# Transposes by halves over three banks, head weights with four stationary columns, and changes of order, in a hybrid attention step on eight cores

**Profiler page.** One profiled execution on the slowest core, in us unless ns is written; L12 is line 12 of the kernel. 1 busy time (PEld: TensorE's weight loads), 2 busy tenths in 40 slices (PEclk: granted clock), 3 DMA queues, 4 the chain that ended last, 5 costly groups with the idle time before them and its releaser, 6 DMA issues.

```text
span 286.9 us, 4678 instructions; the slowest of 8 cores (257.7 to 286.9 us)
## 1 busy us (share of the span) xinstructions
PE 261.8 (91%) x1887; PEld 209.1 (73%) x1887; DVE 170.6 (59%) x361; ACT 98.7 (34%) x197; POOL 48.4 (17%) x41
## 2 busy tenths in 40 slices
PE   1629889999999999999999999999979798999996
PEld 0029755554779687688999779978867673989995
DVE  1175476360334999998999158557999885024222
ACT  3474133230536201113131493266423764350000
POOL 0000000000014000000002246028999000001300
PEclk9999798888868888888888888888997997799999
DMA  6999999999968084425752161998829003930011
GB/s 120 281 309 332 331 322 322 331 296 346 321 129 294 2 292 128 167 78 216 288 201 101 27 265 34 284 267 294 295 73 348 19 2 105 333 148 2 1 41 40
DMA packets 10566, 55.85 MB, mean 195 GB/s; under 512 B 1408, under 2 KB 5440, under 8 KB 7856
## 3 DMA queue, kind: packets, MB, share of 16 engines
q1 hardware_dynamic: 10544, 55.55, 59.4%
HBM read 54.37 MB, written 1.18 MB: 194 GB/s over the span
## 4 chain that ended last, share of the span: by engine, by line
PE 70%; DMA 14%; DVE 7%; issue 3%; SPq 3%; DVEq 0%; ACT 0%; ACTq 0%
PE PS L456 34%; DMA WR<-in_ada 14%; PE PS L760 5%; PE PS L496 4%; DVE SCS L1161 3%; PE PS L683 3%; PE PS L750 3%; DVE M L1159 2%; PE PS L481 2%; PE PS L643 2%; PE PS L631 2%; PE PS L569 2%; PE PS L435 2%; PE PS L554 2%; SPq L338 1%
## 5 line engine op out<-in xcount | busy, mean ns | idle before, releaser
L456 PE MATMUL PS<-HT,WR 128*128 128x136 f32 (+2 forms) x544 | 78.3, 314 | 0.0
L456 PEld LDWEIGHTS PS<-HT,WR 128*128 128x128 f32 (+1 forms) x544 | 75.3, 217 | 3.8 <-issue 1.5
L1167 DVE TENSOR_SCALAR_CACHE_REDUCE TIE<-SC,CUT 128x1024 bf16<-128x1024 f32 x32 | 40.9, 1278 | 1.1
L456 PE MATMUL PS<-WR,HT 128*128 128x128 f32 (+4 forms) x176 | 29.6, 329 | 0.0
L456 PEld LDWEIGHTS PS<-WR,HT 128*128 128x128 f32 (+2 forms) x176 | 25.4, 204 | 4.1 <-issue 1.0
L496 PE MATMUL PS<-HT,WR 128*128 128x362 f32 (+1 forms) x48 | 19.5, 551 | 0.0
L899 ACT ACTIVATE PB<-PB,NM 128x256 f32<-128x256 f32 (+3 forms) x18 | 14.4, 802 | 13.1 <-DVE NM L1223 12.9
L968 POOL TENSOR_TENSOR BTB<-BTB,PENB 128x2048 f32<-128x2048 f32 x1 | 4.5, 4546 | 84.3 <-DMA BTB<-bvd 84.3
L1017 POOL TENSOR_TENSOR BTA<-BTA,SC 128x1024 f32<-128x1024 f32 x8 | 18.6, 2354 | 0.1
L809 ACT ACTIVATE HT<-HT,MOD,SCL 128x1024 f32<-128x1024 f32 (+3 forms) x16 | 9.0, 631 | 22.7 <-DVE SCL L1080 17.4
L631 PE MATMUL PS<-CONST,PB 128*128 128x128 f32 (+2 forms) x87 | 13.7, 291 | 2.8 <-ACT PT L889 2.1
(11 more groups left out here) (176 smaller groups left out, 373.5 us busy)
## 6 DMA issues: line engine op xcount, KB each, us to landing
WR<-in_ada SPq DMA_DIRECT2D x4, 2048.0 KB, 36.4
WR<-in_g SPq DMA_DIRECT2D x4, 2048.0 KB, 9.3
WR<-in_gate SPq DMA_DIRECT2D x2, 2048.0 KB, 27.5
BTA<-bvd SPq DMA_DIRECT2D x1, 4096.0 KB, 24.0
WOUT<-in_w_out SPq DMA_DIRECT2D x1, 4096.0 KB, 15.6
HT<-in_x_t SPq DMA_DIRECT2D x6, 612.0 KB, 14.3
WR<-in_k_idx SPq DMA_DIRECT2D x2, 1032.0 KB, 30.9
WR<-in_aq SPq DMA_DIRECT2D x1, 2048.0 KB, 8.4
```

The costliest lines, as they stand in the source:

```text
L456: last = T.matmul(out, lhs(k), rhs(k), start=(k == 0), stop=(k == KD - 1))
L1167: link(V.tensor_scalar(TIE[:], SC[:], cut, float(-KSEL), op, ALU.add, accum_out=OVER[:]))
```

**Timings so far.**

- median of three runs: 288.86 us
- the profiled execution: 288.74 us, span 286.9 us on its slowest core (core 3)
- spans of the cores: cores 0, 1, 6, 7: 257.7 to 259.6 us, granted clock 0.974 to 0.993; cores 2 to 5: 283.1 to 286.9 us, clock 0.866 to 0.876
- TensorE busy: 261.8 us (91%), weight loads 209.1 us
- VectorE busy: 170.6 us (59%)
- ScalarE, GpSimd busy: 98.7 us, 48.4 us
- chain that ended last: TensorE 70%, DMA 14%, VectorE 7%

**Task.**

```python
shift, scale, gate = silu(c) @ w_ada + b_ada
h = rmsnorm(x) * (1 + scale) + shift
p = split(h @ w_in)       # a_q a_k a_v a_z  i_q i_k i_w  b_q b_k b_v b_z  g_a g_b
# branch A: top-k keys of an indexer with 4 heads, dim 64
score = sum_h relu(i_q[h] . i_k / 8) * i_w[h] / 2, inadmissible keys at -1e30
keep the 256 best keys per query (sample: 144), softmax over them with a bias
# branch B: own chunk and two before it, softmax with a sink per head
o_a = (att_a * silu(z_a)) @ w_oa ; o_b = (att_b * silu(z_b)) @ w_ob
y = x + gate * ((sigmoid(g_a) * o_a + sigmoid(g_b) * o_b) @ w_out)
```

**Change tried.**

1. The head weights: before, the own queries' h was stationary and the 4 columns of weights moved, in two groups of 8 matmuls. Now the 4 columns of weights are stationary, the 136 columns of own h move, alternating with the sample's index keys, and two small transposes bring the result back, behind the last keys.
2. The transposes of the A units: by halves of four blocks, over banks 0, 1, 3 in turn, each half with semaphores of its own; before, all eight blocks went to banks 0 and 1, after the copy of the unit before.
3. The order: the second half of the k_idx weights is loaded behind ada2 and ada3; the first block of h is announced by halves of its first 1024 columns; VectorE writes the mask of A behind B's units 0 and 1; part 0 of B's output comes ahead of the products of A's sample unit.

```diff
@@ sync
-            sp.dma_start(WR[1][:, n:2 * n], t["k_idx"][:, n:2 * n]).then_inc(S["kidx_rest"], 16)
             load(3)
             load(4)
+            sp.dma_start(WR[1][:, n:2 * n], t["k_idx"][:, n:2 * n]).then_inc(S["kidx_rest"], 16)
@@ tensor
             def index_and_keys(k, piece=None):
-                wait_h(k)
+                if k:
+                    wait_h(k)
...
                 for half in range(2):
+                    if k == 0:
+                        pe.wait_ge(S["h0_half"], half + 1)
...
+                if k == 0:
+                    wait_h(0)
+                    pe.wait_ge(S["rstd_act"], 3)
...
-                    job(("iks",))
-                    job(("iw",))
+                    sample_keys_and_head_weights()
+            def sample_keys_and_head_weights():
+                w, keys, heads = chunk("k_idx"), bank(BANK[JI[("iks",)]]), bank(BANK[JI[("iw",)]])
+                pe.wait_ge(S["mrow_done"], 4)
+                for k in range(KD):
+                    a = T.matmul(keys[0:HD, 0:DEC], w[:, k, 128:128 + HD], HT[:, k, SALL:QRY], start=(k == 0), stop=(k == KD - 1))
+                    b = T.matmul(heads[HD:HD + 4, 0:OWNW], w[:, k, 512:516], own(k), start=(k == 0), stop=(k == KD - 1))
+                a.then_inc(S["job_pe"], 1)
+                b.then_inc(S["job_pe"], 1)
+            def head_weights_by_query():
+                pe.wait_ge(S["job_ev"], JI[("iw",)] + 1)
+                T.transpose(bank(3)[:, 0:4], IWT[HD:HD + 4, 0:128], IDF[HD:HD + 4, HD:HD + 4])
+                T.transpose(bank(3)[0:QS, 4:8], IWT[HD:HD + 4, 128:OWNW], IDF[HD:HD + 4, HD:HD + 4]).then_inc(S["iwt_pe"], 1)
...
                 for k in range(5, KD):
                     index_and_keys(k)
+                head_weights_by_query()
...
             def transposes(u):
                 pe.wait_ge(S["exp_done"], u + 1)
+                r = rows(u)
+                if u >= UA:
+                    for h, b0, nb in halves(u):
+                        if h >= 3:
+                            pe.wait_ge(S["tevh_act"], h - 2)
+                        for b in range(b0, b0 + nb):
+                            m = min(128, nkeys(u) - 128 * b)
+                            last = T.transpose(bank(T_BANKS[h % 3])[0:m, 128 * (b - b0):128 * (b - b0) + r], PB[u % 3][0:r, 128 * b:128 * b + m], IDF[0:r, 0:r])
+                        last.then_inc(S["trh_pe"], 1)
+                    return
                 if u >= 1:
                     wait_transposed(u - 1)
...
             for s in range(UA + 2, NU + 3):
                 if s == USA:
+                    pe.wait_ge(S["min_done"], USA)
+                    b_output(0)
                     pe.wait_ge(S["mask_done"], 2)
...
-                if s in (USA, NU):
-                    pe.wait_ge(S["min_done"], USA)
-                    b_output(s - USA)
+                if s == NU:
+                    b_output(1)
@@ scalar
                 elif kind == "iw":
-                    A.activation(IW[:, 0:4], b[:, 0:4], ACT.Copy)
-                    last = A.activation(IW[0:QS, 4:8], b[0:QS, 4:8], ACT.Copy)
+                    last = A.activation(IWT[HD:HD + 4, :], b[HD:HD + 4, 0:OWNW], ACT.Copy)
...
                     evacuate(("iw",))
+                    act.wait_ge(S["iwt_pe"], 1)
+                    A.activation(IW[:, 0:4], bank(3)[:, 0:4], ACT.Copy)
+                    A.activation(IW[0:QS, 4:8], bank(3)[0:QS, 4:8], ACT.Copy).then_inc(S["iwt_ev"], 1)
@@ vector
-            link(V.scalar_tensor_tensor(out=SC[:], in0=SC[:], scalar=cut, in1=TIE[:], op0=ALU.is_lt, op1=ALU.max))
-            V.scalar_tensor_tensor(out=SC[:], in0=SC[:], scalar=NEG_BIG, in1=PEN[:], op0=ALU.mult, op1=ALU.max).then_inc(S["mask_done"], 1)
...
                 unit(2 * n, 0, USB)
                 unit(2 * n + 1, 0, USB)
+                if n == 0:
+                    link(V.scalar_tensor_tensor(out=SC[:], in0=SC[:], scalar=cut, in1=TIE[:], op0=ALU.is_lt, op1=ALU.max))
+                    V.scalar_tensor_tensor(out=SC[:], in0=SC[:], scalar=NEG_BIG, in1=PEN[:], op0=ALU.mult, op1=ALU.max).then_inc(S["mask_done"], 1)
                 pick(SCS[:], QS, 2 + n // 2, 2 + n // 2)
```

More of the change, by code:

```diff
@@ L150, in build_program @@
         BVS = at("BVS", [16, BIAS_ALL], F32, G0)
+        IWT = at("IWT", [128, OWNW], F32, G0)
         SC = new("SC", [128, SEQ])
@@ L179, in build_program @@
         names = ("small_in const_in relb_in oneh_in pen_in penb_in sik_in sk_in skb_in sva_in svb_in xo_in "
-                 "sq_act rms_pe rms_bc x0_dve ry_act rsqrt_done rstd_act xn_dve kidx_rest c_sig c_ready ada_pe mrow_done mod_pe scl_ready "
+                 "sq_act rms_pe rms_bc x0_dve ry_act rsqrt_done rstd_act xn_dve h0_half kidx_rest c_sig c_ready ada_pe mrow_done mod_pe scl_ready "
                  "h_act h_dve bias_pe bias_ev bvd_out bta_in btb_in bts_in btb_masked "
                  "job_pe job_ev score_pe relu_done acc_done sel_step mask_done maskp const_bf ones_ready act_step ms_pe root_act newton_m newton_y "
-                 "norm_pool qts_done zt_done gate_done qk_pe min_done exp_done tr_pe tev_act pv_pe "
+                 "norm_pool qts_done zt_done gate_done qk_pe iwt_pe iwt_ev min_done exp_done tr_pe tev_act trh_pe tevh_act pv_pe "
                  "sink_sum sink_exp rdx_ready atts_n den_bc atts_tr zt_den att_done ob_pe ob_dve o_pe o_dve m_pool y_pe y_dve "
@@ L288, in tbanks, with halves @@
             if u < USB:
-                return PS[:, 5 + 2 * (u % 2):6 + 2 * (u % 2), :]
-            return PS[:, 2:3, :] if u == USB else PS[:, 0:2, :]
+                return PS[:, 5 + 2 * (u % 2), :]
+            return PS[:, 2, :]
+        T_BANKS = (0, 1, 3)
+        def halves(u):
+            return [(2 * (u - UA) + j, 4 * j, min(4, nblocks(u) - 4 * j)) for j in range(2)]
         PV_BANK, SAMPLE_BANK = (3, 2), (0, 3)
@@ L304, in build_program @@
         H_COLUMNS = ((slice(0, SALL), 0), (slice(SALL, QRY), 1), (slice(QRY, SOWN), 0), (slice(SOWN, TOK), 1))
+        H_FIRST = ((slice(0, 512), 0), (slice(512, SALL), 0)) + H_COLUMNS[1:]
         X_PARTS = (slice(0, 512), slice(512, 896), slice(896, TOK))
@@ L513, in early @@
                 pe.wait_ge(*loaded("k_idx"))
-                pe.wait_ge(S["rstd_act"], 3)
                 index_and_keys(0)
@@ L532, in job @@
                 out, kind = bank(BANK[n]), j[0]
[L533 to L542, removed]
+                if kind == "v":
+                    if j[1] == 0:
+                        pe.wait_ge(S["iwt_ev"], 1)
                     c0, r = (SALL, DEC) if j[1] == 8 else (128 * j[1], 128)
@@ L621, in wait_transposed @@
             def wait_transposed(u):
-                pe.wait_ge(S["tev_act"], u + 1)
+                if u < UA:
+                    pe.wait_ge(S["tev_act"], u + 1)
+                else:
+                    pe.wait_ge(S["tevh_act"], 2 * (u - UA + 1))
             def transposes(u):
                 pe.wait_ge(S["exp_done"], u + 1)
+                r = rows(u)
[8 more added lines that the diff above has]
+                    return
                 if u >= 1:
                     wait_transposed(u - 1)
-                r = rows(u)
                 for b in range(nblocks(u)):
                     m = min(128, nkeys(u) - 128 * b)
-                    last = T.transpose(tbanks(u)[0:m, b // 4, 128 * (b % 4):128 * (b % 4) + r], PB[u % 3][0:r, 128 * b:128 * b + m], IDF[0:r, 0:r])
+                    last = T.transpose(tbanks(u)[0:m, 128 * b:128 * b + r], PB[u % 3][0:r, 128 * b:128 * b + m], IDF[0:r, 0:r])
                 last.then_inc(S["tr_pe"], 1)
@@ L877, in transposed @@
             def transposed(u):
-                act.wait_ge(S["tr_pe"], u + 1)
+                if u < UA:
+                    act.wait_ge(S["tr_pe"], u + 1)
                 if u >= 4:
                     act.wait_ge(S["pv_pe"], pv_count(u - 4))
[L882 to L887, removed]
+                r = rows(u)
+                for h, b0, nb in halves(u) if u >= UA else ((0, 0, nblocks(u)),):
+                    if u >= UA:
+                        act.wait_ge(S["trh_pe"], h + 1)
+                    full = min(nb, nkeys(u) // 128 - b0)
+                    src = (bank(T_BANKS[h % 3]) if u >= UA else tbanks(u)).rearrange("p (b n) -> p b n", b=4)
+                    dst = pt(u)[:, 128 * b0:128 * (b0 + nb)].rearrange("p (b n) -> p b n", b=nb)
                     if full:
                         last = A.activation(dst[:, 0:full, 0:r], src[:, 0:full, 0:r], ACT.Copy)
[L890 to L893, removed]
+                    if full < nb:
+                        m = nkeys(u) % 128
+                        last = A.activation(dst[0:m, full, 0:r], src[0:m, full, 0:r], ACT.Copy)
+                    last.then_inc(S["tevh_act" if u >= UA else "tev_act"], 1)
             def exps(u):
@@ L1091, in modulate @@
                 dve.wait_ge(*((S["xn_dve"], k) if k else (S["x0_dve"], 3)))
-                for c, m in H_COLUMNS:
```

(9 more changed lines are left out.)

**After the run.** Change in run time: -7.0%.

The changed kernel takes 268.82 us (median of ten executions), the kernel before 288.98 us (median of ten); the ratio is 0.9302, interval 0.9254 to 0.9351. This is 7% faster, outside the range of the prediction. A single execution of the changed kernel took 299.42 us, with four of its cores at a mean clock of 0.815 to 0.864, and is left out of the ratio, while all ten of the kernel before took 286.4 to 290.3 us.

The account below looks back on a forecast made before the run. The prediction took TensorE, busy almost without a gap on lower-clock core 3, to bound the kernel. Head weights 1.4 + clock dip 1.3 + head 0.5 - tail 0.9 = 2.3 us less, giving 286.6 us, range 283.8 to 289.0.

Parts of the forecast that it names:

- What bounds the kernel: Whole span on core 3, a lower-clock core: TensorE is busy almost throughout, so only shortening its work or waits counts.
- The head: First index product starts on half of h and later ada pieces land sooner; TensorE waits little: 0.5 us saved at best.
- The head weights: 16 passes of 136 columns interleaved with sample keys take 2.3 us, plus 0.4 us for two transposes: 1.4 us saved.
- a wait for IQLO: At the products of the index, which wait for IQLO, ready at 79.8: not much more can be gained there.
- The clock dip behind the 4-column passes: Right behind those passes the clock falls from 0.81 to a mean of 0.63 over six microseconds; vanishing gives 1.3 us.
- Transposes over three banks: In the A units VectorE sets the period of 3.16 us, so freeing banks earlier gains nothing.
- The mask moved behind units 0 and 1: Moving the mask behind units 0 and 1 uses VectorE idle time and costs nothing.
- The tail: B's moved output block waits for the last A unit's reduction: 1.1 us of work lost, partly in low clock; 0.9 us.
- The range and the chances: Whole kernel: 283.8 to 289.0 us; faster by over 1% 0.40, within 1% 0.54, slower by over 1% 0.06.
- The strongest way to the other side: Clock dip stays or moves to the wait for IQLO, and the tail's longer idle deepens low clock there: 289.5 us.

**Why the prediction was wrong.**

The main cause of the measured outcome is the granted clock of TensorE, not its work. In the kernel before, pairs of cores (2 to 5 in the profiled execution) were granted 0.81 of the clock from 41 to 43 us, 4 to 5 us behind the first index product, to 200 to 203 us, and the slowest of them set the time; cores that kept the clock took 257.7 to 259.6 us, those that did not 283.1 to 286.9 us. In the changed kernel no core of the profiled execution fell. The edit that does it is the first index product starting on half of the first block of h: put into the kernel before alone, it gave 263.25 us, with no fall in four executions, beside 288.08 us and falls in six of seven for the kernel before on the same chip. The new order of the loads alone gave 287.41 us, with falls in five of five; the changed kernel with the old head (the first block of h awaited whole, the old order of the loads) fell in three of five, and with only the order of the tail put back in none of four.

Point by point:

- **What bounds the kernel.** It was said that TensorE is busy throughout on one of the four cores with the lower clock, and that a change counts by its work or its waits. True of the work, but here the step failed that decided: the 0.81 was taken as given, though the table of cores already showed four cores 24 to 29 us shorter with the same program. A third way of saving, the level of the clock, was open; it brought 20 us, nine times the 2.3 us that were forecast.
- **The head, "0.5 us at best".** This was the failed step as the prediction put it. In work there was little to have, as was said: counted from the product with MROW just ahead, the first products with 364 moving columns start 3.39 us later on core 3 instead of 3.99 us, so 0.6 us are saved. In clock it carries everything: core 3 writes the sample's mask (MASKS) at 212.7 instead of 238.4 us, 25.7 us earlier.
- **The head weights, 1.4 us saved.** Wrong in sign. It was supposed that the products with 4 stationary columns run beside those of the sample keys, 2.3 us for both. They take turns, 0.58 us per pair, 4.7 us in all, where the old form takes 3.44 us at full clock; the two transposes add about 0.2 us, so 1.4 us are lost. The limit that was named beside it, a wait for IQLO, did not bind: TensorE came to the first score product without a wait in both kernels (81.20 us before, 76.19 us after, on core 3).
- **The clock dip behind the 4-column passes, 1.3 us back.** Right: the dip to half clock is gone. At the end of those passes or right behind them it came on 28 of 48 cores in the profiled executions of the six kernels with the old head weights (3 of 8 in the kernel before, 4 of 8 in the kernel before with the start by halves), on fallen and on unfallen cores, and on none of 40 in the five kernels with the new ones. On a core at full clock it costs about 1.7 us (estimated from three windows of 2 us of core 7 before, at 0.90, 0.50 and 0.74). So it about pays for what the new head weights lose, on the cores that had it.
- **Transposes over three banks, nothing.** Right for the pace: VectorE's reductions of the A units still start every 3.16 us (203.32, 206.48, 209.64 on core 3). TensorE's short waits for ScalarE's copies (2.7 us on core 0 before) are gone; it is done earlier with each unit and waits longer ahead of the tail instead: 2.24 us for MASKS on core 3 with the old tail, 1.25 us on core 0 before. That ends with MASKS either way, so nothing is won or lost.
- **The mask moved behind units 0 and 1, nothing.** Nearly: from the first products of B to the first of A core 0 takes 28.0 us before (157.7 to 185.7) and 28.4 us after, and 28.4 us in the changed kernel with the old tail as well. That is 0.4 us lost.
- **The tail, 0.9 us lost.** Right in kind, too small. The 1.1 us for the order was sized well: TensorE's work starts again 1.6 us behind the start of MASKS instead of 0.5 us (core 3, changed kernel against the same with the old tail). What was missing is that the half clock behind the wait lasts longer: 10.2 us instead of 6.8 us on that core, which is 1.7 us of work. Together that is 2.8 us, and from MASKS to the first product with w_oa cores 0 and 3 do take 26.1 us instead of 23.3 us. In medians, with only the order of the tail put back the changed kernel took 265.22 us instead of 268.82 us, but these are from two batches.
- **The range and the chances.** The strongest way to the other side was sought in the clock, but only as a longer or deeper dip. That cores might keep full clock instead of 0.81 was given no chance, and the range of 283.8 to 289.0 us had no room for it. That the change made the kernel 7% faster is luck as seen from the prediction: the edit that did it stood there for 0.5 us of waiting. The rest of the change costs time: with the first block of h awaited whole, it ran 1.1% (0.6 to 1.65%) behind the kernel before where no core of either fell.

What is not settled is why the start by halves keeps the clock. Filling the idle 1.1 us ahead of the product, with the product itself unchanged, also kept it in four of five executions; keeping the idle stretch but starting by halves kept it in four of four. Both fit the idea that cores fall when TensorE comes out of idleness straight into two halves side by side, but waiting for both halves together gave one fall in twelve on a chip where the kernel before fell in only 5 of 23, which separates nothing. That any small shift of the first product is enough stays possible too.

Also open is most of some 2 us between the kernel before with the start by halves (263.25 us) and the changed kernel with the old tail (265.22 us) in the same batch. The mask that was moved holds 0.4 us of them, and on two of eight cores of the second kernel half clock in the tail lasts 10.2 instead of 6.8 us, which makes it 1.5 us longer there.

**What to carry to other kernels.**

Look at the view of the cores before any row: when cores with the same program differ by 10% in span and in granted clock, as here, the first question is what the slower ones did when their clock fell. Look at more than one core for a dip as well: core 3 and core 7 had it here, cores 0 and 2 did not. Read the price of an edit also from a core at full clock, since waits and work shift against each other with the clock. A fall that comes only in some executions is measured by its share among many on one chip, and an edit that prevents it can hide that the rest of a change is slower: here 263.25 us with the one edit, 268.82 us with all.

**What the runs showed of the hardware that was not expected.**

- The granted clock had a level of 0.81, held for some 160 us, beside full and half. It took pairs of cores (0 and 1, 2 and 3, and so on): six cores but not 2 and 3 in one profiled execution, 2 to 5 in another.
- A core either fell 4 to 5 us behind its first index product or, in the profiled executions, not for the next 150 us, though the work there is the same. The kernel before with the start by halves differs from the kernel before by about 1 us of TensorE's time at that start, and by 25 us at the end.
- The share of executions with such a fall differs between batches on different chips, too: the same kernel had it in 10 of 10, 6 of 7, 5 of 7 and 5 of 23 executions.
- At the end of 32 passes in which 4 columns moved through 128 stationary ones, or right behind them, TensorE was granted half clock for 3 us and more on 28 of 48 cores, though core 3, for one, was busy through all of it (6.00 of 6 us). With the 4 columns stationary and 136 moving no core of 40 had that.
- fp32 matmuls of 4 and of 64 stationary columns on different columns of the array, alternating, took turns (a pair every 0.58 us), while two of 64 columns with 512 moving ones did overlap: 1.08 us for the four passes of both halves together, 1.44 us where the second half started later.
- Behind a wait of TensorE at the tail of 1.25 to 1.28 us half clock lasted 0 to 6.8 us in the kernel before, behind 2.24 us 6.8 to 10.2 us, and behind 3.40 us 10.2 to 13.6 us.
